# Seven input projections per layer multiplied as three fp32r products of a divided weight, with contiguous loads of the small parameters

## The edit

Seven of the chunks of each layer (u, hq, hf, hv, hg, gate chunks 0 and 1) are now divided by ScalarE and VectorE as the feed-forward chunks are: there are two buffers for the high part, used in turn, and the remainder is written over the raw chunk. The transposed hidden state hT is divided once per layer into hT_h and hT_l. TensorE then multiplies three fp32r products in place of each float32 product. The chunks cq, kvi and gate chunks 2 to 11 stay as they were. The small parameters of both layers are loaded once, at the start, as contiguous rows from ScalarE's queue, and TensorE transposes them into place.

```diff
+        hT_h = place("hT_h", [P, KD, T], F32R, gates_at + 8192)
+        hT_l = place("hT_l", [P, KD, T], F32R, gates_at + 16384)
+        high = [place("high0", [P, SLOT], F32R, ssm_base + 12288), place("high1", [P, SLOT], F32R, kT_at)]
+        low = [place(f"low{i}", [P, SLOT], F32R, raw_at + 4 * SLOT * i) for i in range(RAW)]
...
+        DIVIDED = ("u", "hq", "hf", "hv", "hg", "g0", "g1")
...
             def tables(l):
-                pool.dma_start(lam[:, 0, :], lam_re[l].rearrange("(j g) p -> (g p) j", g=2),
-                               allow_slow_non_contiguous=True).then_inc(S("lam_in"), 16)
-                pool.dma_start(lam[:, 1, :], lam_im[l].rearrange("(j g) p -> (g p) j", g=2),
-                               allow_slow_non_contiguous=True).then_inc(S("lam_in"), 16)
...
+            def high_part(i, l):
+                n = job_at[divided_label(i, l)]
+                act.wait_ge(raw_full[n % RAW], full_value[n])
+                if i >= 2:
+                    full(act, *divided_label(i - 2, l))
+                act.activation(high_of(i), raw[n % RAW], ACT.Copy).then_inc(S("high_made"), 1)
...
+            act.dma_start(dt_rows, log_dt.rearrange("l (j g) -> j l g", g=2)).then_inc(S("dt_in"), 16)
+            for c, src in enumerate((lam_re, lam_im)):
+                act.dma_start(lam_rows[:, :, c, :], src.rearrange("l (j g) p -> j l (g p)", g=2)).then_inc(S("lam_in"), 16)
+            for c, src in ((D_COL, ssm_d), (GLU_COL, b_glu), (QN_COL, q_norm_g), (KVN_COL, kv_norm_g), (LB_COL, lb_logits)):
+                src = src.rearrange("l (m p) -> (l m) p", p=P)
+                act.dma_start(col_rows[c:c + src.shape[0], :], src).then_inc(S("cols_in"), 16)
...
+                for g in range(4):
+                    taken(act, *(("xT", g) if l == 0 else ("hT", 0, 1, g)))
+                act.activation(hT_h, hT, ACT.Copy).then_inc(S("hT_high"), 1)
+                high_part(0, l)
...
+                high_part(1, l)
                 evac(uT, ("u", l), by(256))
+                high_part(2, l)
                 evac(hq, ("hq", l), by(256))
+                high_part(3, l)
                 evac(hP, ("hf", l), by(256), last=False, func=ACT.Sigmoid)
                 evac(hk, ("hf", l), by(256), func=ACT.Sigmoid, scale=-1.0)
...
+                high_part(4, l)
                 evac(hv, ("hv", l), by(256))
+                high_part(5, l)
                 act.activation(hgs, by(256)(full(act, "hg", l)), ACT.Sigmoid).then_inc(S("hg_sig"), 1)
+                high_part(6, l)
...
+            def by_column_3(i, l, halves=(0, 1)):
+                wh, wl = halves_of(i, l)
...
+                for m in halves:
+                    cs, dst = slice(m * P, (m + 1) * P), b[:, 256 * m:256 * m + 256]
+                    for k in range(KD):
+                        mm(dst, wh[:, k, cs], hT_h[:, k, :], k == 0, False)
+                        mm(dst, wh[:, k, cs], hT_l[:, k, :], False, False)
+                        ins = mm(dst, wl[:, k, cs], hT_h[:, k, :], False, k == KD - 1)
...
                     for tb in range(TB):
                         block_transposed(tb, "xT")
+                    pe.wait_ge(S("lam_in"), 32), pe.wait_ge(S("dt_rows"), DEPTH)
+                    b = bank_for("lam")
+                    for i in range(DEPTH * 3):
+                        ins = pe.transpose(b[:, STILES * i:STILES * (i + 1)], lam_rows[:, i // 3, i % 3, :], ident[0:STILES, 0:STILES])
+                    done(ins, "lam")
+                    pe.wait_ge(S("cols_in"), 80)
+                    done(pe.transpose(bank_for("cols")[:, 0:18], col_rows, ident[0:18, 0:18]), "cols")
...
-                for name in ("u", "hq", "hf"):
-                    by_column((name, l), (name, l))
-                for name in ("hv", "hg"):
-                    by_token((name, l), (name, l), 256, hT)
+                pe.wait_ge(S("hT_low"), L)
+                for i in range(3):
+                    by_column_3(i, l)
+                for i in (3, 4):
+                    by_token_3(i, l)
...
+            def low_part(i, l):
+                n = job_at[divided_label(i, l)]
+                dve.wait_ge(S("high_made"), divided_at(i, l) + 1)
+                dve.tensor_tensor(low[n % RAW], raw[n % RAW], high_of(i).bitcast(F32), ALU.subtract
+                                  ).then_inc(S("low_made"), 1)
...
+                dve.wait_ge(S("hT_high"), L)
+                dve.tensor_tensor(hT_l, hT, hT_h.bitcast(F32), ALU.subtract).then_inc(S("hT_low"), 1)
+                for i in range(3):
+                    low_part(i, l)
```

More of the change, by code:

```diff
@@ L48, in psum_plan @@
         use(g, "xT", g)
+    use(4, "lam"), use(5, "cols")
     for l in range(DEPTH):
@@ L207, in hybrid_kernel @@
         bank_free = [S(f"bank_free{i}") for i in range(8)]
+        raw_at = arena[0]
         raw = [sb(f"raw{i}", [P, SLOT]) for i in range(RAW)]
@@ L225, in hybrid_kernel @@
         jf = sb("jf", [P, P], I32)
-        lam = sb("lam", [P, 3, STILES])
+        lam_t = sb("lam_t", [P, DEPTH, 3, STILES])
         mag = sb("mag", [P, STILES])
@@ L231, in hybrid_kernel @@
         ccT = sb("ccT", [P, 2, 2, P])
-        scol = sb("scol", [P, 11])
-        lbl = sb("lbl", [P, 2, 2])
+        cols = sb("cols", [P, 24])
         hgn = sb("hgn", [P, HG_K])
@@ L240, in hybrid_kernel @@
         hT = sb("hT", [P, KD, T])
+        gates_at = arena[0]
         gates = sb("gates", [P, 24, T])
@@ L247, in hybrid_kernel @@
         qiT = sb("qiT", [P, 2, T])
+        kT_at = arena[0]
         kT = sb("kT", [P, 4, T])
@@ L321, in hybrid_kernel @@
         b_tmp = place("b_tmp", [P, 2, STILES, SSM_C], F32, ssm_base + 5120)
+        lam_rows = place("lam_rows", [STILES, DEPTH, 3, P], F32, ssm_base + 8192)
+        dt_rows = place("dt_rows", [STILES, DEPTH, 2], F32, ssm_base + 12288)
+        col_rows = place("col_rows", [18, P], F32, ssm_base + 12544)
+        D_COL, GLU_COL, QN_COL, KVN_COL, LB_COL = 0, 2 * DEPTH, 4 * DEPTH, 6 * DEPTH, 7 * DEPTH
+        assert LB_COL + 4 == 18
+        lb_diff, lb_low, lb_span = cols[:, 18:20], cols[:, 20:22], cols[:, 22:24]
         assert max(mix_end, ffn_end, moe_end) <= nc.sbuf_usable_end
@@ L335, in hybrid_kernel @@
         LAYER = lambda l: l + 1
+        DIVIDED = ("u", "hq", "hf", "hv", "hg", "g0", "g1")
+        divided_label = lambda i, l: ("gate", l, i - 5) if i >= 5 else (DIVIDED[i], l)
+        divided_at = lambda i, l: len(DIVIDED) * l + i
+        high_of = lambda i: high[(0, 1, 0, 1, 0, 1, 0)[i]]
         def wide(ap, shape):
@@ L553, in tables @@
             def tables(l):
-                pool.dma_start(lam[:, 0, :], lam_re[l].rearrange("(j g) p -> (g p) j", g=2),
-                               allow_slow_non_contiguous=True).then_inc(S("lam_in"), 16)
-                pool.dma_start(lam[:, 1, :], lam_im[l].rearrange("(j g) p -> (g p) j", g=2),
-                               allow_slow_non_contiguous=True).then_inc(S("lam_in"), 16)
[L559 to L562, removed]
+                lam = lam_t[:, l]
                 pool.wait_ge(S("dt"), LAYER(l))
@@ L646, in _ @@
                     pool.dma_start(c_raw[:, ri], src[l].rearrange("(m g) c p -> (g c) m p", m=2)).then_inc(S("bc_in"), 16)
[L647 to L655, removed]
                 pool.dma_start(hgn, hg_norm_g[l:l + 1, :].to_broadcast((P, HG_K))).then_inc(S("col_in"), 16)
@@ L749, in ssm_exps @@
             def ssm_exps(l):
-                act.wait_ge(S("lam_in"), 64 * LAYER(l))
-                act.activation(sc[:, 0, :], lam[:, 2, :], ACT.Exp).then_inc(S("dt"), 1)
+                act.activation(sc[:, 0, :], lam_t[:, l, 2, :], ACT.Exp).then_inc(S("dt"), 1)
                 act.wait_ge(S("expo"), LAYER(l))
@@ L776, in _ @@
                 evac(hT[:, 4 * kk:4 * kk + 4, tb * P:(tb + 1) * P], ("xT", g), by(P))
+            evac(lam_t.rearrange("p l c j -> p (l c j)"), ("lam",), lambda b: b[:, 0:DEPTH * 3 * STILES])
+            evac(cols[:, 0:18], ("cols",), lambda b: b[:, 0:18])
+            taken(act, "lam")
             ssm_exps(0)
@@ L779, in _ @@
                 L = LAYER(l)
+                for g in range(4):
+                    taken(act, *(("xT", g) if l == 0 else ("hT", 0, 1, g)))
+                act.activation(hT_h, hT, ACT.Copy).then_inc(S("hT_high"), 1)
+                high_part(0, l)
                 for tb in range(TB):
-                    act.activation(hre[:, tb, :], by(256)(full(act, "cq", l))[:, tb, :], ACT.Square,
+                    act.activation(ho[:, tb, :], by(256)(full(act, "cq", l))[:, tb, :], ACT.Square,
                                    accum_out=MS[:, tb:tb + 1]).then_inc(S("squares"), 1)
                 for tb in range(TB):
-                    act.activation(him[:, tb, 0:128], by(256)(full(act, "kvi", l))[:, tb, 0:128], ACT.Square,
+                    act.activation(hoT[:, tb, 0:128], by(256)(full(act, "kvi", l))[:, tb, 0:128], ACT.Square,
                                    accum_out=MS[:, 2 + tb:3 + tb]).then_inc(S("squares"), 1)
@@ L798, in _ @@
```

(74 more changed lines are left out.)

## What the kernel has to compute

```python
DEPTH = 2
for l in range(DEPTH):
    proj = h @ w_in[l]              # h: 256 x 1024, w_in[l]: 1024 x 4804, float32
    u, hq, hf, hi, hg, cq, ckv, kidx, widx, gates = jnp.split(proj, split_at, axis=-1)
    y_ssm = s5_branch(u, ssm_log_dt[l], ssm_lambda_re[l], ssm_lambda_im[l], ...)
    y_hg = hgrn2_branch(hq, hf, hi, hg, lower_bounds[l], hgrn_norm_g[l], hgrn_w_out[l])
    y_att = dsa_branch(cq, ckv, kidx, widx, attn_q_norm_g[l], attn_kv_norm_g[l], ...)
    g = jax.nn.sigmoid(gates).reshape(bsz, seq, N_BRANCHES, D_MODEL)
    mixed = g[:, :, 0] * y_ssm + g[:, :, 1] * y_hg + g[:, :, 2] * y_att
```

## Baseline

| | before |
|---|---|
| median of 3 runs | 1780.47 us (1779.81 to 1781.7) |
| the profiled execution: time | 1777.74 us |
| the profiled execution: span | 1775.9 us |
| busy PE (TensorE) | 1713.7 us, 96% |
| busy DVE (VectorE) | 1257.1 us, 71% |
| busy ACT (ScalarE) | 911.1 us, 51% |
| busy POOL (GpSimd) | 268.4 us, 15% |
| chain that ended last | PE 88%, DVE 5%, POOL 2%, issue 2%, ACT 2%, DMA 1% |

### One profiled run, no edit

How to read it: one execution, slowest core, us unless ns; L and a number is a source line. 1 busy time by engine, 2 the same in 40 slices (tenths; PEclk the granted TensorE clock), 3 DMA queues, 4 the chain that set the end, 5 groups by cost and what they waited for, 6 DMA issues and landing times.

```text
span 1775.9 us, 23119 instructions
## 1 busy us (share of the span) xinstructions
PE 1713.7 (96%) x8668; PEld 1444.9 (81%) x8668; DVE 1257.1 (71%) x1177; ACT 911.1 (51%) x788; POOL 268.4 (15%) x411
## 2 busy tenths in 40 slices
PE   7999999999999999999999999999999999999994
PEld 6877788999888777788888888888888888888883
DVE  1184745446415565669889889889898898898895
ACT  2221003534222210267777777777777777777772
POOL 6810531394230044100000000000000000000000
PEclk9999999999999999899999999999999999999998
DMA  9431138655354304569999999899999899999991
GB/s 250 161 118 72 55 120 224 201 189 185 101 173 143 118 31 142 190 240 366 351 348 371 325 372 367 323 369 369 327 374 375 319 370 346 349 370 328 372 372 50
DMA packets 229330, 454.07 MB, mean 256 GB/s; under 512 B 7905, under 2 KB 78561, under 8 KB 229265
## 3 DMA queue, kind: packets, MB, share of 16 engines
q1 hardware_dynamic: 227120, 448.33, 70.6%
q0 software_dynamic: 2144, 4.86, 1.6%
HBM read 452.10 MB, written 1.05 MB: 255 GB/s over the span
## 4 chain that ended last, share of the span: by engine, by line
PE 88%; DVE 5%; POOL 2%; issue 2%; ACT 2%; DMA 1%; DVEq 0%; SPq 0%; ACTq 0%; POOLq 0%
PE bank L947 81%; PE bank L1324 2%; PE bank L1391 1%; DMA raw<-in_w_in_dram 1%; ACT split L772 1%; PE bank L1166 1%; PE bank L1156 1%; PE bank L994 1%; DVE y_l L1785 1%; PE bank L1410 0%; POOL stat L631 0%; DVE work L1534 0%; PE bank L1411 0%; DVE score L1527 0%; DVE top L1533 0%
## 5 line engine op out<-in xcount | busy, mean ns | idle before, releaser
L1459 DVE TENSOR_TENSOR split<-raw,split 128x2048 fp32r<-128x2048 f32 x336 | 768.1, 2291 | 111.1 <-ACT split L772 107.5
L772 ACT ACTIVATE split<-raw 128x2048 fp32r<-128x2048 f32 x336 | 643.5, 1918 | 222.6 <-PE bank L947 222.6
L947 PE MATMUL bank<-split,xe_h 128*128 128x512 f32 x1792 | 575.4, 393 | 1.1 <-DVE xe_l L1750 1.1
L947 PEld LDWEIGHTS bank<-split,xe_h 128*128 128x128 f32 x1792 | 337.2, 188 | 71.8 <-issue 1.4
L947 PE MATMUL bank<-split,xe_l 128*128 128x512 f32 x896 | 349.5, 390 | 0.0
L947 PE MATMUL bank<-split,et_h 128*128 128x512 f32 x896 | 285.7, 390 | 2.1 <-DVE et_l L1771 2.1
L947 PE MATMUL bank<-hT,raw 128*128 128x256 f32 x960 | 215.1, 383 | 0.0
L630 POOL TENSOR_SCALAR stat<-stat 128x1 f32<-128x1 f32 (+1 forms) x10 | 1.9, 192 | 1362.1 <-DVE stat L1467 1147.7
L947 PEld LDWEIGHTS bank<-hT,raw 128*128 128x128 f32 x960 | 181.5, 191 | 28.5 <-issue 3.3
L947 PEld LDWEIGHTS bank<-split,et_h 128*128 128x128 f32 x896 | 168.2, 188 | 37.2 <-DVE et_l L1771 2.3
L947 PEld LDWEIGHTS bank<-split,xe_l 128*128 128x128 f32 x896 | 168.8, 188 | 33.4
(11 more groups left out here) (334 smaller groups left out, 1729.8 us busy)
## 6 DMA issues: line engine op xcount, KB each, us to landing
raw<-in_moe_w_gate_dram SPq DMA_DIRECT2D x112, 1024.0 KB, 5.9
raw<-in_moe_w_up_dram SPq DMA_DIRECT2D x112, 1024.0 KB, 5.6
raw<-in_moe_w_down_dram SPq DMA_DIRECT2D x112, 1024.0 KB, 5.4
raw<-in_w_in_dram SPq DMA_DIRECT2D x36, 1024.0 KB, 5.0
raw<-in_ffn_w_gate_dram SPq DMA_DIRECT2D x11, 1024.0 KB, 5.2
raw<-in_ffn_w_up_dram SPq DMA_DIRECT2D x11, 1024.0 KB, 5.2
raw<-in_ffn_w_down_dram SPq DMA_DIRECT2D x11, 1024.0 KB, 5.8
raw<-in_w_o_dram SPq DMA_DIRECT2D x8, 1024.0 KB, 5.3
```

The source lines that it names most:

```text
L772: act.activation(whi[(N_SPLIT + j) % SPLIT], raw[s], ACT.Copy).then_inc(S("hi_full"), 1)
L947: ins = pe.matmul(dst, lhs, rhs, start=start, stop=stop)
L1459: dve.tensor_tensor(wlo[m], raw[s], whi[m].bitcast(F32), ALU.subtract).then_inc(S("lo_full"), 1)
```

## Forecast, written ahead of the run

TensorE was taken to bound the stretch from kvi to the index scores. 1780.5 - 16.9 (divided chunks) - 4 (start) + 5 (hand-off waits) = 1764.6 us; predicted 1764.5 us, between 1758 and 1772.

## Timing with the edit

Change in run time: -0.38%.

| | before | after |
|---|---|---|
| median of 11 runs | 1780.47 us (1777.93 to 1786.45) | 1772.88 us (1769.06 to 1778.91) |
| ratio to before | 1 | 0.9962, 95% interval 0.9947 to 0.9977 |
| the profiled execution: time, span | 1777.74 us, 1775.9 us | 1771.05 us, 1769.3 us |
| mean granted clock of TensorE | 0.986 | 0.979 |

The account below looks back on a forecast made before the run.

Parts of the forecast that it names:

- What bounds the stretch: From kvi to the index scores, both layers: TensorE runs almost without a gap, so its savings move everything behind; 16.9 us.
- The size of a divided chunk: Each of 14 chunks on TensorE: three fp32r products take 5.76 us in place of 6.97 us, 1.21 us less.
- The start: At kvi: contiguous loads take off 5 us, transposes waiting for VectorE's first work put 1 us back.
- The hand-off: High parts and remainders mostly hide; TensorE waits about 2 us at hg per layer, 1 us for hT: 5 us back.
- VectorE's 19 us of new work per layer: VectorE's added work in each layer comes before its selection and costs nothing more.
- The way to the other side: Hand-off doesn't overlap: each of 14 chunks takes 3.1 us more, some 1820 us; chance of slower 0.03.

## Review

### Why the prediction was off: the direction right, half the gain lost to TensorE's clock

**What bounds the stretch: right up to the selection.** The prediction said that TensorE is almost without a gap from kvi to the index scores, that VectorE's selection waits for these scores, and that what TensorE saves moves everything behind it. The first two hold; the last holds up to the selection and not to the end. In the profile after, layer 1's selection starts 13.5 us sooner than before (538.18 against 551.68 us).

**The size of a divided chunk: right.** 5.76 us in place of 6.97 us were forecast. Three divided chunks of layer 1 took 17.21 us, 5.74 us each.

**The start: too small.** The prediction counted 4 us net for the contiguous loads. Alone they brought the kernel to 1771.97 us, 8.2 us less, and with fillers in TensorE's gaps from 1774.66 to 1768.14 us, 6.5 us less. Up to the first chunk behind kvi the timeline shows 5.7 us. The rest fits a place the prediction didn't look at: GpSimd waited for the scattered lam until 20.5 us, and with the loads alone it ended its rotation tables at 81.3 us in place of 94.6 us, clear of VectorE's selection.

**The hand-off: 5 us forecast in both layers, all of layer 0's gain measured.** The step that failed here is the sentence that VectorE's 19 us of new work per layer come before its selection "and cost nothing more". They held up GpSimd: a step of 0.20 us took 2.20 us beside VectorE's subtraction. In layer 0 GpSimd makes the rms that hv's remainder waits for, now ready at 41.1 us in place of 37.1 us, and TensorE waited 4.7 us there, where the forecast had 2 us, and for hg. GpSimd also makes the rotation tables, which end at 95.1 us in place of the 81.3 us with the loads alone, and slow the selection: its steps of 0.29 and 0.35 us take 2.01 and 1.87 us. With only layer 1 divided, and TensorE's gaps filled, the kernel took 1760.37 us; with both layers divided 1760.49 us. Layer 0's seven chunks, 6 us by the forecast (7 times 1.21 us less 2.5 us), were worth nothing that can be measured. The wait, a stretch of low clock behind it (43 to 51 us, 3.4 us lost, with both layers divided and fillers) and the slower selection stand in the traces; how the loss divides among them isn't shown. In layer 1, where GpSimd has little to do at that time (8.8 of 55 us, against 57.9 of 65 us in layer 0), the wait was 0.7 us and the seven chunks brought 7.8 us (1768.14 to 1760.37 us). By the Trainium skill, page "SBUF — State Buffer", section "Who interferes with whom", a VectorE instruction with two inputs in SBUF, as this subtraction is, contends with a GpSimd instruction that reads SBUF, and the shared pair of ports is an exclusive lock. The trace agrees: GpSimd's step starts at 16.69 us, 0.15 us behind VectorE's subtraction of 2.29 us, and ends with it.

**The main cause of the missing gain: TensorE's clock.** The step that failed most is that the prediction took the lead at the selection for the lead at the end. In layer 1 the lead was 13.5 us at the selection and 5.5 us at 640 us, because the granted clock stood at 1.2 in place of 2.4 GHz from 614 to 632 us: the same four groups of products took 24.0 us in place of 15.8 us. In its profiled execution the kernel before had full clock there, after the very same gaps (1.57, 0.83, 0.34 and 1.05 us). Four filler products per layer in those gaps brought the changed kernel from 1772.88 to 1760.49 us and the kernel before from 1780.19 to 1774.66 us. With them the change is worth 14.2 us, close to the 16 us of the forecast; without them 7.6 us. So some 6.6 us went to the clock, give or take 3 or 4 us, which is most of the 8.4 us by which the forecast was missed. That the sum with fillers comes so near is partly luck: the loads brought 2.5 us more, layer 1 about 2 us more and layer 0 about 6 us less than was said.

**The way to the other side.** The fear was that hand-offs wouldn't overlap at all, at 1820 us. They do: between 11 and 80 us TensorE waited for one remainder, 4.7 us, and in layer 1 for 0.7 us.

**What stays open.** Why the clock fell between 600 and 640 us in the trace after the change and not in the one before, behind the same gaps, isn't shown. In layer 0 it fell in both. Over the 11 runs of the changed kernel the span goes roughly with the mean clock, from 1767.3 us at 0.982 to 1777.2 us at 0.978, so the length of the low stretches differs from run to run. Nor do fillers always prevent one: with the contiguous loads alone and fillers the clock was low from 623 to 630 us. And it wasn't tried to divide layer 0's chunks with GpSimd's tables moved elsewhere.

### What to carry to other kernels

A lead at one stage is a lead at the end only if TensorE's clock stays up in between: look at the granted clock of the windows behind the change, before and after, and where it falls behind a cluster of gaps of one microsecond, try products of that length in them. When work is given to VectorE, look at what GpSimd does at the same time, and at who waits for GpSimd, also far behind. And take a change with two parts apart: here a rearranged load of a few kilobytes did without fillers what the whole change did.

### What the runs showed that was not expected

- The granted clock stayed at its lower level for 18 us (614 to 632 us) behind four gaps of 0.34 to 1.57 us, while TensorE was busy in all of that time. The Trainium skill, page "TensorE: Matmul & The Clock Gate", section "A second HAM failure mode: psum-queue depth-cycling", tells of a kernel whose many micro-idles make the clock go back and forth; the trace agrees in that no gap between 600 us and the fall was longer than 1.57 us, though the same gaps left the clock at full in the profiled execution of the kernel before.
- Low stretches also came where no filler was put: with fillers both kernels have one of 8 us behind the selection of layer 0 (123 to 131 us before, 118 to 126 us after), where without them it was 5 and 4 us. Whether the fillers do that isn't shown. They still paid, 5.5 and 12.4 us.
- Four scattered loads of lam and log_dt, a few kilobytes, were issued from 3.8 us on and there at 20.4 us, and TensorE waited 4 us for the chunk of 1 MB that was loaded beside them; as contiguous rows they were transposed and in use at 10.8 us.
